# Reordering the mixer's projections: compression ahead of the third, the fourth's weight split during it, a quarter of the fifth ahead of the first scores

**Trace summary.** How to read it: one execution, slowest core, us unless ns; L and a number is a source line. 1 busy time by engine, 2 the same in 40 slices (tenths; PEclk the granted TensorE clock), 3 DMA queues, 4 the chain that set the end, 5 groups by cost and what they waited for, 6 DMA issues and landing times.

```text
span 1119.0 us, 13749 instructions
## 1 busy us (share of the span) xinstructions
PE 1079.7 (96%) x5217; PEld 834.0 (75%) x5221; DVE 824.5 (74%) x1458; ACT 500.2 (45%) x868; POOL 12.0 (1%) x30
## 2 busy tenths in 40 slices
PE   5999999999989999999999999999998999999998
PEld 1688888865766688888878888886567767888886
DVE  1766997876987885886687789887879787655644
ACT  2543442423577564343434433432265666443431
POOL 4000000000000000000000000000000000000000
PEclk9999999999989999999999999999998999999999
DMA  9899999455622179996439999964573213867532
GB/s 361 267 377 361 381 380 317 146 185 116 239 76 76 38 278 320 308 324 213 155 114 337 346 382 385 355 209 138 134 272 105 75 40 136 269 234 236 197 113 75
DMA packets 149365, 253.70 MB, mean 227 GB/s; under 512 B 9638, under 2 KB 119860, under 8 KB 141108
## 3 DMA queue, kind: packets, MB, share of 16 engines
q1 hardware_dynamic: 148596, 251.53, 65.4%
q10 hardware_dynamic: 704, 1.30, 0.3%
HBM read 251.76 MB, written 1.05 MB: 226 GB/s over the span
## 4 chain that ended last, share of the span: by engine, by line
PE 87%; DVE 7%; ACT 2%; DMA 2%; issue 1%; SPq 0%; DVEq 0%; ACTq 0%
PE ps L693 12%; PE ps L695 12%; PE ps L694 12%; PE ps L723 8%; PE ps L727 8%; PE ps L725 8%; PE ps L845 6%; DMA ada<-in_ada_w_dram 2%; PE ps L890 2%; PE ps L705 2%; PE ps L901 2%; PE ps L674 1%; PE ps L672 1%; PE ps L673 1%; PE ps L924 1%; PE ps L659 1%
## 5 line engine op out<-in xcount | busy, mean ns | idle before, releaser
L693 PE MATMUL ps<-wh,uh 128*128 128x512 f32 x576 | 227.3, 395 | 0.0
L695 PE MATMUL ps<-wlo,uh 128*128 128x512 f32 x576 | 224.6, 390 | 0.0
L694 PE MATMUL ps<-wh,ul 128*128 128x512 f32 x576 | 224.2, 389 | 0.0
L1645 DVE TENSOR_TENSOR wlo<-wide,wh 128x1024 fp32r<-128x1024 f32 x176 | 207.5, 1219 | 16.2 <-ACT wh L1183 14.5
L1183 ACT CAST wh<-wide 128x1024 fp32r<-128x1024 f32 x176 | 175.9, 1049 | 16.0 <-DMA wide<-in_ffn_w_in_dram 15.9
L1255 ACT ACTIVATE fs<-ps 128x512 f32<-128x512 f32 x40 | 24.0, 599 | 284.2 <-PE ps L695 275.1
L1800 DVE TENSOR_TENSOR fa<-fs,ps 128x512 f32<-128x512 f32 x40 | 27.5, 688 | 138.0 <-ACT fs L1255 137.4
L723 PE MATMUL ps<-th,fh 128*128 128x512 f32 x320 | 128.1, 400 | 0.0
L695 PEld LDWEIGHTS ps<-wlo,uh 128*128 128x128 f32 x576 | 108.1, 188 | 23.0
L727 PE MATMUL ps<-tlo,fh 128*128 128x512 f32 x320 | 124.9, 390 | 0.0
L725 PE MATMUL ps<-th,fl 128*128 128x512 f32 x320 | 124.6, 389 | 0.0
(11 more groups left out here) (363 smaller groups left out, 1534.6 us busy)
## 6 DMA issues: line engine op xcount, KB each, us to landing
wide<-in_ffn_w_in_dram SPq DMA_DIRECT2D x176, 512.0 KB, 6.6
ada<-in_ada_w_dram SPq DMA_DIRECT2D x60, 1024.0 KB, 7.2
tall<-in_ffn_w_out_dram SPq DMA_DIRECT2D x44, 1024.0 KB, 5.2
wide<-in_w_in_dram SPq DMA_DIRECT2D x14, 1024.0 KB, 7.7
tall<-in_w_out_dram SPq DMA_DIRECT2D x8, 1024.0 KB, 8.6
ada<-in_ada_w_dram SPq DMA_DIRECT2D x16, 512.0 KB, 6.0
wide<-in_c_cmp_w_dram SPq DMA_DIRECT2D x4, 1024.0 KB, 10.1
wide<-in_w_in_dram SPq DMA_DIRECT2D x4, 832.0 KB, 7.8
```

The lines of the kernel that those rows point to most:

```text
L693: mm(o, uh[:, k, rows_], wh[:, hsl, :, k, :], start=(k == 0), stop=False, skip_group_check=True)
L694: mm(o, ul[:, k, rows_], wh[:, hsl, :, k, :], start=False, stop=False, skip_group_check=True)
L695: i = mm(o, uh[:, k, rows_], wlo[:, s, :, k, :], start=False, stop=(k == KD - 1), skip_group_check=True)
L1645: tt(wlo[:, n % 2, :, ks, :], raw, wh[:, (n + 1) % 2, :, ks, :].bitcast(F32), ALU.subtract)\
```

**Timings so far.**

| | before |
|---|---|
| time, median of 3 runs | 1119.61 us (1118.16 to 1119.7) |
| the profiled execution | 1120.81 us, span 1119.0 us, granted clock 0.992 |
| PE busy | 1079.7 us (96%) |
| DVE busy | 824.5 us (74%) |
| ACT busy | 500.2 us (45%) |
| F_A on PE, first layer | 259.32 to 273.32 us, then `hid` to 276.9 |
| qb and kb transposes on PE | 1.9 us |
| F_CQ on PE, first layer | 280.9 to 292.1 us, a quarter 2.7 us |
| first scores on PE | 294.79 us; DVE starts on them at 295.93 us |
| DVE from 292.3 to 318.3 us | no idle time |
| chain that ended last | PE 87%, DVE 7%, ACT 2%, DMA 2%, issue 1% |

**Reference program.**

```python
def compress_blocks(z, pe, w1, w2):
    ...
    blocks = blocks + pe[None, None, :, None, :]
    flat = jnp.moveaxis(blocks, 3, 2).reshape(b, n_cmp, hkv, C_CMP_BLOCK * d)
    return jax.nn.silu(flat @ w1) @ w2

def hybrid_mixer(u, ...):
    (a_q, a_k, a_v, b_cq, b_ckv, b_kr, c_q,
     c_kc, c_vc, c_ks, c_vs, c_kw, c_vw, c_gf) = jnp.split(u @ w_in, splits, axis=-1)
    qa = apply_rope(rms_norm(heads(a_q, A_HEADS), a_qk_g[0]), cos64, sin64)
    ka = apply_rope(rms_norm(heads(a_k, A_KV_HEADS), a_qk_g[1]), cos64, sin64)
    o_a = banded_attention(qa, ka, heads(a_v, A_KV_HEADS), A_WINDOW, a_sinks)
    ...
    o_b = causal_attention(jnp.concatenate([q_nope, q_pe], axis=-1), k_b, v_b)
    qc = rms_norm(heads(c_q, C_HEADS), c_qk_g[0])
    qc_rot = apply_rope(qc, cos64, sin64)
    k_cmp = rms_norm(compress_blocks(heads(c_kc, C_KV_HEADS), c_cmp_pe[0], c_cmp_w1[0], c_cmp_w2[0]), c_qk_g[1])
    v_cmp = compress_blocks(heads(c_vc, C_KV_HEADS), c_cmp_pe[1], c_cmp_w1[1], c_cmp_w2[1])
    ...
    o_cmp, o_slc = nsa_compressed_selected(qc, qc_rot, k_cmp, v_cmp, k_slc, heads(c_vs, C_KV_HEADS))
    o_win = banded_attention(qc_rot, k_win, heads(c_vw, C_KV_HEADS), C_WINDOW)
    o_c = gates[..., 0:1] * o_cmp + gates[..., 1:2] * o_slc + gates[..., 2:3] * o_win
    o = jnp.concatenate([o_a.reshape(b, t, -1), o_b.reshape(b, t, -1), o_c.reshape(b, t, -1)], axis=-1)
    return o @ w_out
```

**Patch.**

- The compression's `hid` matmuls come before F_A's projection instead of behind it. F_A is projected one token tile at a time: tile 0, then the qb and kb transposes and the hidden transpose, then tile 1, with the compression's second matmuls (`w2`) in the middle of it.
- F_CQ takes the `wide` slot of the compression weights and is loaded when `hid` is done; F_CK takes F_A's slot and is loaded when F_A is done. F_CQ's PSUM banks are now 0 and 1, which are F_A's.
- ScalarE rounds all four quarters of F_CQ behind `hid`'s silu and ahead of F_A's first copy; VectorE makes their rests, then the compressed keys (`kc`), and then the norm and rope of F_A's queries and keys (`qa`).
- F_CK's first quarter is projected ahead of the first scores, the other three behind them.

```diff
--- before.py
+++ after.py
@@ -69,7 +69,7 @@
 WIDE_A, WIDE_M, WIDE_B, WIDE = 0, NPAIR, NPAIR + 6, 2 * NPAIR + 6
 TALL_A, TALL_M, TALL_B, TALL = 0, NPAIR, NPAIR + 4, 2 * NPAIR + 4
 
-F_LAT, F_CMPIN, F_A, F_CMPW, F_CQ, F_CK = range(6)
+F_LAT, F_CMPIN, F_A, F_CMPW, F_CK, F_CQ = range(6)
 T_AQ, T_AK, T_CQ, T_KS, T_KW = range(5)
 TABLES = ((G_A, T_AQ), (G_A + HD, T_AK), (G_C, T_CQ), (G_C + 2 * HD, T_KS), (G_C + 3 * HD, T_KW))
 CHUNKS = (F_LAT, F_CMPIN, F_A, F_CQ, F_CK)
@@ -340,7 +340,7 @@
 
             return (l, 1) if f == 0 else (l + 1, 0) if l + 1 < DEPTH else None
 
-        PREP = ["lat", "qb", "kb", "qa", "kc", "cq", "cr", "ck", "cmp"]
+        PREP = ["lat", "qb", "kb", "kc", "qa", "cq", "cr", "ck", "cmp"]
 
         def rows_at(l, j, m):
 
@@ -434,7 +434,7 @@
                 if b >= 2:
                     sp.wait_ge(gu_ready, gu_at(l, f, b - 2, c))
                 elif f == 1:
-                    sp.wait_ge(proj, projected(l, (F_CQ, F_CK)[b]))
+                    sp.wait_ge(proj, projected(l, (F_CK, F_CQ)[b]))
                 elif l:
                     sp.wait_ge(gu_ready, gu_at(l - 1, 1, NB - 2 + b, c))
                 else:
@@ -570,12 +570,12 @@
                 w1_src = c_cmp_w1[l].rearrange("a (m p) n -> p (a m) n", p=P)
                 fill_wide(l, n, [(w1[r:r + 64, :, :], w1_src[r:r + 64, :, :]) for r in (0, 64)],
                           (proj, projected(l, F_CMPIN)))
-                n += 1
+                n = WIDE_M + F_CQ
                 fill_wide(l, n, row_halves(n, 928),
+                          (aux_ready, aux_at(l, "hid")))
+                n = WIDE_M + F_CK
+                fill_wide(l, n, row_halves(n, 1696),
                           (proj, projected(l, F_A)))
-                n += 1
-                fill_wide(l, n, row_halves(n, 1696),
-                          (aux_ready, aux_at(l, "hid")))
 
                 def out_rows(m):
                     fill_tall(l, TALL_M + m, w_out[l, m * 256:(m + 1) * 256, :].rearrange("(a p) n -> p a n", p=P))
@@ -830,7 +830,7 @@
                     pe.wait_ge(*aux_done(AUXN[g - 4], l))
                 return ps[:, 4 + g % 4, :]
 
-            def project(l, fill, width, banks):
+            def project(l, fill, width, banks, tiles=range(NT), interlude=None):
                 n = WIDE_M + fill
                 wv = wide[:, n % 2, 0:KD * width].rearrange("p (k n) -> p k n", k=KD)
                 wide_wait(pe, l, n)
@@ -838,8 +838,10 @@
                 if c >= 2:
 
                     pe.wait_ge(pcopy, l * 2 * len(CHUNKS) + 2 * (c if fill == F_CK else c - 1))
-                for t in range(NT):
+                for t in tiles:
                     for k in range(KD):
+                        if interlude and k == 4:
+                            interlude()
                         if fill == F_LAT:
                             pe.wait_ge(uf_ready if k < 4 else u_ready, u_at(l, 1, 4 * t + k % 4))
                         i = mm(ps[:, banks + t, 0:width], u[:, k, t * P:(t + 1) * P], wv[:, k, :],
@@ -848,13 +850,15 @@
                     if fill == F_LAT and t == 0:
                         turn_rows(l, 1, 1)
 
-            def project_split(l, fill, banks):
+            def project_split(l, fill, banks, quarters=range(4)):
 
                 n, c = WIDE_M + fill, CHUNKS.index(fill)
-                pe.wait_ge(pcopy, l * 2 * len(CHUNKS) + 2 * (c if fill == F_CK else c - 1))
+                pe.wait_ge(pcopy, l * 2 * len(CHUNKS) + 2 * (c - 1))
+                if fill == F_CQ:
+                    pe.wait_ge(pcopy, l * 2 * len(CHUNKS) + 2 * c)
                 pe.wait_ge(muh_ready, l + 1)
                 pe.wait_ge(mul_ready_, l + 1)
-                for q in range(4):
+                for q in quarters:
                     pe.wait_ge(mwh_ready, quarter_at(l, fill, q))
                     for t in range(NT):
                         for k in (2 * q, 2 * q + 1):
@@ -978,7 +982,6 @@
                     i = mm(bank[:, t * 24:(t + 1) * 24], gfT[:, t * P:(t + 1) * P], gw[:, :], start=True, stop=True)
                 i.then_inc(aux_ready, 1)
 
-                project(l, F_A, 512, 0)
                 n = WIDE_M + F_CMPW
                 w1 = wide[:, n % 2, :].rearrange("p (a m n) -> p a m n", a=2, m=CL // 2)
                 bank = aux_open(l, "hid")
@@ -998,6 +1001,7 @@
                     turn(l, name, [(b * SEQ + t * P, src[:, t, g0 + b, :, :].rearrange("p a n -> p (a n)"))
                                    for b in range(2) for t in range(NT)])
 
+                project(l, F_A, 512, 0, (0,))
                 for nm, src in (("qb", qb), ("kb", kb)):
                     pe.wait_ge(prep, prep_at(l, nm))
                     for g in range(2):
@@ -1007,25 +1011,30 @@
                 pe.wait_ge(*aux_done("hid", l))
                 r = slice(0, 64 + 2 * NCMP)
                 tr(bank[:, r], hidr[r, :], ident[r, r]).then_inc(aux_ready, 1)
-                bank = aux_open(l, "w2")
-                pe.wait_ge(*aux_done("hidt", l))
-                for g in range(2):
-                    mm(bank[0:NCMP, g * HD:(g + 1) * HD], hidk[:, g, 0:NCMP], w2[:, 0, :], start=True, stop=True)
-                for g in range(2):
-                    i = mm(bank[:, (2 + g) * HD:(3 + g) * HD], hidv[:, g, :, :].rearrange("p r b -> p (r b)"),
-                           w2[:, 1, :], start=True, stop=True)
-                i.then_inc(aux_ready, 1)
+
+                def compressed_kv():
+                    bank = aux_open(l, "w2")
+                    pe.wait_ge(*aux_done("hidt", l))
+                    for g in range(2):
+                        mm(bank[0:NCMP, g * HD:(g + 1) * HD], hidk[:, g, 0:NCMP], w2[:, 0, :], start=True, stop=True)
+                    for g in range(2):
+                        i = mm(bank[:, (2 + g) * HD:(3 + g) * HD], hidv[:, g, :, :].rearrange("p r b -> p (r b)"),
+                               w2[:, 1, :], start=True, stop=True)
+                    i.then_inc(aux_ready, 1)
+
+                project(l, F_A, 512, 0, (1,), compressed_kv)
                 pe.wait_ge(mod_red, rounds_at(l, 0, ROUNDS[0] + 1))
-                project_split(l, F_CQ, 2)
+                project_split(l, F_CQ, 0)
                 pe.wait_ge(prep, prep_at(l, "qa"))
                 pairs("qa", qa, (0, 1))
                 doubled("ka", kad, 0)
                 pe.wait_ge(prep, prep_at(l, "kc"))
                 turn(l, "kc", [(P * g, kcd[:, g, :, :].rearrange("p a n -> p (a n)")) for g in range(2)])
+                project_split(l, F_CK, 2, (0,))
                 pe.wait_ge(*aux_done("ka", l))
-                pe.wait_ge(pcopy, l * 10 + 6)
+                pe.wait_ge(pcopy, l * 10 + 8)
                 scores(l, 0)
-                project_split(l, F_CK, 2)
+                project_split(l, F_CK, 2, (1, 2, 3))
                 cq = pq[:, :, :].rearrange("p t (a n) -> p t a n", a=C_H)
 
                 for n in range(1, NU + 3):
@@ -1259,10 +1268,10 @@
                         round_tall(l, 2 * f, 2 * b + a)
                 last_block(l, f)
 
-            def copy_proj(l, chunk):
+            def copy_proj(l, chunk, tiles=range(NT)):
                 fill = CHUNKS[chunk]
-                bank = 2 if fill == F_CK else 2 * (chunk % 2)
-                for t in range(NT):
+                bank = {F_CQ: 0, F_CK: 2}.get(fill, 2 * (chunk % 2))
+                for t in tiles:
                     act.wait_ge(proj, l * 2 * len(CHUNKS) + (2 * chunk + t + 1))
                     src = ps[:, bank + t, :]
                     if fill == F_LAT:
@@ -1327,11 +1336,13 @@
                     nc.scalar.copy(mwh[:, ks, :], wide[:, n % 2, :].rearrange("p (k n) -> p k n", k=KD)[:, ks, :])\
                         .then_inc(mwh_ready, 1)
 
-                copy_proj(l, 2)
                 aux_wait(l, "hid")
                 b = aux_bank("hid")
                 A(hidr[0:2 * NCMP, :], ps[0:2 * NCMP, b, 0:P], ACT.Silu)
                 A(hidr[64:64 + 2 * NCMP, :], ps[64:64 + 2 * NCMP, b, 0:P], ACT.Silu).then_inc(aux_act, 1)
+                for q in range(4):
+                    round_rows(F_CQ, q)
+                copy_proj(l, 2, (0,))
                 out_of(l, "qb0", qbT[:, 0:2, :], 96)
                 out_of(l, "qb1", qbT[:, 2:4, :], 96)
                 out_of(l, "kb0", kbT[:, 0:2, :], 96)
@@ -1341,14 +1352,11 @@
                 nc.scalar.copy(hidk[:, :, 0:NCMP], ps[:, b, 0:2 * NCMP].rearrange("p (g b) -> p g b", g=2))
                 nc.scalar.copy(hidv[:, :, :, 0:NCMP], ps[:, b, 64:64 + 2 * NCMP].rearrange("p (g b) -> p g b", g=2)
                                .unsqueeze(2).broadcast_to([P, 2, 4, NCMP])).then_inc(aux_act, 1)
-                for q in range(2):
-                    round_rows(F_CQ, q)
                 aux_wait(l, "w2")
                 b = aux_bank("w2")
                 nc.scalar.copy(kcn[0:NCMP, :, :], ps[0:NCMP, b, 0:P].rearrange("p (g n) -> p g n", g=2))
```

(21 more changed lines are left out.)

**Estimate beforehand.** TensorE was taken to set the pace up to F_CQ's end, VectorE from the first scores on; +3.4 us a layer, +6.8 for two, less about 1, gave 1125.5 us, 8 in 10 between 1120.5 and 1129.

**After the run.** Slower: a run takes 1.3% more time than it did.

| | before | after |
|---|---|---|
| time, median of 4 runs | 1119.65 us (1118.16 to 1122.92) | 1133.46 us (1130.31 to 1136.95) |
| ratio | | 1.0129, 95% interval 1.011 to 1.0147 |
| the profiled execution | 1120.81 us, span 1119.0 us | 1132.64 us, span 1130.8 us |
| PE busy, DVE busy, ACT busy | 1079.7, 824.5, 500.2 us | 1081.1, 825.8, 501.4 us |

A forecast was written before the change was run, and what follows sets the result against it.

The forecast's parts named there:

- the new wait: TensorE, after tile 0 and the qb and kb transposes, idles 2.7 us a layer until ScalarE's copy frees qb0's bank.
- wait for qb0's bank: At the transpose after the qb and kb transposes, TensorE was to idle 2.7 us a layer behind ScalarE's rounding and copies.
- wait of the fourth projection for the bank that it now shares with the third: Before F_CQ starts, bank 0, now shared with F_A, must be copied out first: 1.1 us more a layer.
- wait of the compression's first matmuls for their weights: At the hid matmuls ahead of F_A, no such wait was counted; they were to start at 259.3 us.
- low clock behind the wait for qb0's bank: On TensorE behind the wait for qb0's bank, the prediction had no term for a lower clock.
- waits for the copy of the hidden values (hidv), gone: Between the hidden transpose and the second compression matmuls, now inside F_A: a 1.1 us wait removed per layer.
- VectorE starts later on the first scores: After F_CQ's end, VectorE was to start on the first scores 0.7 us a layer later than before.
- taken off at the end: From the two-layer sum of +6.8 us, about 1 us was deducted since the weights may land a little sooner.
- VectorE decides the next 25 us: From the first scores on, VectorE and not TensorE sets the pace, so filling the 1.6 us kaT gap gives nothing back.
- The shared bank: F_CQ now uses F_A's bank 0, which must be copied out first: 1.1 us more a layer.
- The hid matmuls can start where F_A did: At the compression's start, the hid matmuls (3.7 us) were to begin at 259.3 us, where F_A began before.
- The discount: At the end of the sum, about 1 us was taken off since the weights may land a little sooner.

**Why the prediction was wrong.**

**The main cause was found, its price was not.** The forecast was a loss of some 6 us (1125.5 us); the kernel lost 13.8 us (1119.65 to 1133.46). The main cause is one ordering on ScalarE: it rounds all four quarters of the fourth projection's weights, whose halves it can start on at 270.1 and 272.7 us, ahead of its copies of the third projection's first tile and of the first transposed heads (qb0). TensorE is through with that tile at about 271.5 us and with the transposes at 273.4, and its next transpose needs qb0's bank: it waits 2.79 and 2.66 us in the two layers. With those copies alone put ahead of the rounding both waits were gone and the kernel took 1123.58 us, 9.6 us less by the ratios. The prediction had this wait at 2.7 us. In part that is two slips that cancel: the weights landed 8.0 us behind their issue and not 7.4, and the rest of the rounding and the copies took 3.5 us and not 4.1.

**The step that failed: the new wait was priced at its own length.** The prediction took TensorE to go on at full speed behind the wait. In the first layer TensorE's granted clock fell behind the 2.79 us wait (0.69 in the next 5 us, between the levels of 2.4 and 1.2 GHz), and eight matmuls took 5.33 us in place of 3.64. With the wait filled by ten idle matmuls, and everything else kept, no low clock was seen there and the median was 3.9 us lower. The Trainium skill (TensorE: Matmul & The Clock Gate, "A second HAM failure mode: psum-queue depth-cycling") tells of a kernel in which TensorE idled briefly and often between groups of matmuls while it cycled through PSUM banks, and its clock swung between the two levels. This case is a milder one: a single wait for a PSUM bank in a layer, with a low clock behind it in one layer of this trace and not in the other.

The terms, for two layers, in us:

| | forecast | trace |
|---|---|---|
| wait for qb0's bank | 5.4 | 5.45 |
| wait of the fourth projection for the bank that it now shares with the third | 2.2 | 2.5 |
| wait of the compression's first matmuls for their weights | 0 | 1.2 |
| low clock behind the wait for qb0's bank | 0 | 1.7 |
| waits for the copy of the hidden values (hidv), gone | -2.2 | -2.2 |
| VectorE starts later on the first scores | 1.4 | 1.7 |
| taken off at the end | -1 | 0 |
| sum | 5.8 | 10.4 |

**"VectorE decides the next 25 us" was right, and mis-sized a little.** A quarter of the fifth projection ahead of the first scores removed a 1.6 us wait of TensorE and brought nothing, since VectorE got the scores later. The prediction put this at 0.7 us a layer; it measured 0.9 and 0.8 (26.3 and 26.4 us to 27.2 from the end of the fourth projection to the key transposes). With the quarter put back behind the scores, and the fourth projection in its old banks, these stretches were 26.3 us again and the kernel took 1124.69 us, 8.7 us less than the changed one. Of that, 3.7 us in its trace is TensorE's clock behind the key transposes, where that kernel takes 65.05 us a layer to the feed-forward block. The changed kernel takes 66.9 there, but the kernel before takes 66.9 as well: a gain on top, and no part of the loss.

**The shared bank was right.** The wait for the copy of the third projection's second tile was forecast at 1.1 us a layer and measured 1.25 and 1.21.

**"The hid matmuls can start where F_A did" left out a wait.** The compression's first matmuls waited 0.7 and 0.5 us for their weights.

**The discount had no ground.** The prediction took 1 us off because the weights might land a little sooner. They landed later than its own figure, 8.0 and 7.9 us behind the issue against 7.4.

The trace holds 11.8 us of the 13.8 between the medians: the 10.4 us of the table, 0.8 us ahead of the first gate, where the kernels differ in nothing, and 0.6 us not accounted for. The other 2.0 us lie between the traced executions and the medians. The four runs of the changed kernel spread from 1130.3 to 1137.0 us and those with the filled gap over half a microsecond, which suggests that the same clock falls in some executions more than in the traced one; the others were not traced, so this is not shown. The two single repairs (9.6 and 8.7 us) add up to 3.4 us more than both together (14.9 us by the ratios), but that is not clear of the intervals of the four ratios.

The change fails in how its parts are ordered and not in its idea of compressing first: with both orderings undone, and the compression still ahead of the third projection, the kernel took 1117.98 us, ratio 0.9996 (0.9986 to 1.0007) to the kernel before.

**What to carry to other kernels.**

On an engine that takes its work in the order written, work whose data is still on its way must not stand ahead of a copy that frees a bank another engine is about to open: it was worth 9.6 us here, and with the rounding moved behind the copies TensorE did not wait for it. Before filling a wait of one engine, ask which engine sets the stretch behind it: filling TensorE's 1.6 us delayed VectorE by 0.9. Ask of a new TensorE wait ahead of dense matmuls what the granted clock does behind it: behind four such waits of 2.7 to 3.7 us the next eight matmuls took 0, 1.6, 1.7 and 2.5 us more than at full clock.

**What the runs showed of the hardware.**

A wait of 2.79 us in dense work was followed by a granted clock of 0.69 over 5 us; one of 2.66 us in the other layer, with the same work around it, was not. In the kernel with the fifth projection's first quarter put back behind the first scores, a wait of 3.66 us for the same bank was followed by 0.50, and the same eight matmuls took 6.10 us:

```profile
820.56 0.42 PE L1011 MATMUL ps<-cst,rows 94*128 94x94 f32 x1 [3.66 <-ACT qbT L1301]
820.77 6.10 PE L847 MATMUL ps<-wide,u 128*128 128x512 f32 x8
```

Ten bf16 matmuls of idle data in the gap kept the clock at 1.00 there, and the median was 3.9 us lower.

A low clock did not always cost time. In the kernel with the quarter put back, a clock of 0.72 between 315 and 320 us of the first layer shortened TensorE's next wait for VectorE (1.24 us, against 2.85 in the second layer without it) and left the stretch as long as it was (26.27 and 26.26 us).
